# A hybrid encoder layer on one core: retention heads with a shared sample bank and one norm chain, a staged opening

## The chip, the cores and the metric

The kernel runs on one core of one Trainium2 chip. The time is the device time of one execution in microseconds (us), as the median of three runs. A profile of one execution, taken by the hardware profiler, stands beside it.

## What is computed

One inference step of a post-norm encoder layer for 512 frames of a new stream (prompt) and 8 running streams of 16 frames each (sample): 640 rows of width 1024 in all, in float32. The reference, cut to what matters:

```python
def layer(x, pos, conv_buf, S0, ...):
    x = layer_norm(ALPHA * x + 0.5 * swiglu(x, ffn1_w_up, ffn1_w_down), ln1_g, ln1_b)
    h, new_buf, S_new = mixer(x, pos, conv_buf, S0, w_in, conv_w, w_conv_br, w_ret_br, w_out)
    x = layer_norm(ALPHA * x + h, ln2_g, ln2_b)
    x = layer_norm(ALPHA * x + 0.5 * swiglu(x, ffn2_w_up, ffn2_w_down), ln3_g, ln3_b)

def mixer(...):
    cb, cc, ch, q, k, v, g, gc, gr = jnp.split(x @ w_in, offsets, axis=-1)
    yc, new_buf = short_conv(cc * ch, conv_buf, conv_w)
    y_conv = (cb * yc) @ w_conv_br
    o, S_new = retention_seq(rotary(q), rotary(k) * RET_DK ** -0.5, v, S0)   # 4 heads, 256 x 512
    o = (o - mean) * rsqrt(var + GN_EPS)                                      # per head and row
    y_ret = (o * silu(g)) @ w_ret_br
    return (sigmoid(gc) * y_conv + sigmoid(gr) * y_ret) @ w_out, new_buf, S_new

def retention_block(q, k, v, S, lg):
    intra = einsum('bhlm,bmhe->blhe', einsum('blhd,bmhd->bhlm', q, k) * decay, v)
    cross = einsum('blhd,bhde->blhe', q, S) * cross_dec
    S_new = exp(lg * L) * S + einsum('blhd,blhe->bhde', k_dec, v)
    return intra + cross, S_new
```

The outputs are the rows y of both groups, the last two rows of the convolution's input, and the new retention states. The prompt starts from a zero state; each of the eight sample streams has a state of its own in each head.

## The kernel before

**Numbers.** A float32 operand is kept as two parts in a shorter format (fp32r), high and low (`xh` and `xl`, `wh` and `wl`), and a product is three products of parts: high with low, low with high, high with high (`mm3`, the helper `mm` at L834). Weights come as chunks of 128 x 1024 (512 KB). SP issues the load of a raw chunk (L582); the high part is either a second load on GpSimd's queue (`high`, L721) or a copy by ScalarE (L1407), and GpSimd subtracts the two for the low part (`low`, L733). The large products of both FFNs and of the input projection use sums of quarters of x (`t32`, split into `th` and `tl`), which the vector engine makes (`x_sum`, its last two at L1903 and L1906).

**Order.** First FFN, norm, input projection, convolution, four heads, output product, norm, second FFN, last norm. On each engine the instructions are issued in the order in which the kernel's text writes them out for that engine, and the engines meet at counting semaphores. PSUM has eight banks, used in turn: TensorE counts full banks (`psum_full`), the engines that empty them count free ones (`psum_free`). Both are running counts, so a wait on a bank is a wait on everything counted before it. In a head the banks have fixed places `U_V` to `U_S0` behind its first, `u0`, 62 in all; place n stands in the same bank as n - 8.

**The opening.** SP and ScalarE load the first weight chunk in two halves and x in eight pieces (half of the rows, two blocks of 128 of the depth; `X_PIECES`). TensorE runs 24 dummy products on `ones` (`idle_products`) and then four plain units (`unit_of_chunk`, L898), each a chunk with both halves of x: 2 x 8 x 3 = 48 products of 128 x 320. ScalarE makes the high parts (`first_hi_part`), the vector engine the low parts (`first_low_part`, L2348). Two plain tiles follow, each with a sigmoid on ScalarE (`window`, L1449) and products with the part `hl` of the hidden rows on the vector engine (`plain_tile`).

**A head.** TensorE (`head`, L1306): values (5 banks), keys and queries, scores of the prompt and of the sample (four banks, `U_SC` = 10; the vector engine multiplies each by the decay, `decayed`, and the last of them frees all four). Then the samples. The eight states come in two groups of four streams. The first group's 16 products with `state` (`cross`, L1288) and eight plain products of the values `vs` with the sample's scores give one bank; the second group's, in a bank of its own, come much later. Between them: 30 value products of the prompt, one plain unit (the last of the head's gate), and 16 transposes of the normed rows `on` (L1267). Behind the second group come two banks with the prompt's new state (24 products, `U_SP`), eight transposes of the sample's rows, four products with the masked keys (`state_products`, L1277) and the products of the branch (`U_OUT`), for which TensorE asks four free banks. SP loads the second group's states after the first group has been read and then the swish rows of the gate (`head_loads`, L671, L675, L678).

The vector engine in a head (L2395): decays and splits, statistics of five banks (L2444), the roots with ScalarE (`inv_root`, L2172, L1555), `normalise` (L2371), the swish halves, then by turns `gated(n)` (bank times swish, into `ogt`) and `gated_lo(n)` (the low part `ogl`, once ScalarE has made the high part `ogh`). Between these stand the statistics, the root and the norm of a sixth bank, the second sample group (L2468 ff.), the two copies `sp` of the prompt's new state (L2483) and two small gated products for the sample. New states follow (`new_state`, L2496), and the copies of the branch (L2505).

**The last FFN** begins with two plain tiles. Beside the first, the vector engine makes the four sums of x, the first before `plain_tile(0)` and three inside it; the low part `hl` of the tile comes behind them.

Of the kernel before, what the change touches and what calls it, by code (L numbers as in the profile page):

```python
# [7 lines left out]
D = 1024  # L8
# [19 lines left out]
IDLE_START = 24  # L28
# [5 lines left out]
NSPL = 3  # L34
FFN_CHUNKS = 4 + FT
# [6 lines left out]
HEAD_BANKS = 62  # L42
# [3 lines left out]
EXTRA_SLOT = {SECOND - 1: NSPL, SECOND: NSPL,  # L46
              LAST - OUT_PARTS + 1: NSPL, LAST - OUT_PARTS + 2: NSPL + 1, LAST + 1: NSPL, CHUNKS - 1: NSPL}
# [34 lines left out]
def slot_of(c):  # L82

    return SLOTS[c]
# [11 lines left out]
BY_ACT = VALUES_BY_ACT + OUT_BY_ACT  # L96


def loads_of_slot(c):

    return sum(SLOTS[e] == SLOTS[c] for e in range(c + 1))
# [160 lines left out]
T_LOW_ORDER = [(0, 1, 2, 3) if stage == 1 else (0, 2, 1, 3) for stage in range(3)]  # L262
# [36 lines left out]
def build_layer(nc, a):  # L299
# [3 lines left out]
    with ctx:  # L303
# [6 lines left out]

        z = sb("z", [128, TT, D])
# [83 lines left out]
        qx = hm.take("qx", [128, 2, 144])  # L395
# [4 lines left out]
        vs = hm.take("vs", [128, DV])  # L400
# [10 lines left out]
        sc = hm.take("sc", [128, 1424])  # L411
        rot = Region(rot_at).take("rot", [128, 2, NT])
        on = Region(hm.at).take("on", [128, 5, DV])
# [3 lines left out]
        sch, scl = hm.take("sch", [128, 1280], f32r), hm.take("scl", [128, 1280], f32r)  # L417
# [21 lines left out]

        def w_raw(s):  # L440
            return raw[:, s, :] if s < NSPL else raw_x[s - NSPL][:, :]
# [4 lines left out]
        def w_lo(s):  # L446
            return wl[:, s, :] if s < NSPL else wl_x[s - NSPL][:, :]

        ps = ctx.enter_context(nc.psum_tensor("ps", [128, 8, 512], f32))
# [5 lines left out]
        first_half_loaded = sem("first_half_loaded")  # L455
        first_hi, first_low, hi_made = sem("first_hi"), sem("first_low"), sem("hi_made")
# [11 lines left out]
        consts_in, z_in, ln_in, table_in, rope_in, cache_in = (  # L468
            sem(n) for n in ("consts_in", "z_in", "ln_in", "table_in", "rope_in", "cache_in"))
# [57 lines left out]
        def dram_state(t, group, slot, i):  # L527
            return a[t][4 * group + slot, bass.ds(i, 1)].rearrange("o (k p) e -> p (o k) e", p=128)
# [11 lines left out]
        def gated_parts(n):  # L540


            dp, pt = (n // 2, n % 2) if n < 4 else (n - 4, None)
            dvs = slice(2 * dp, 2 * dp + 2)
            if n < 4:
                def part(t):
# [3 lines left out]
            at = 1024 if n == 4 else 0  # L550
            return (ogh[:, dvs, NP:NT], ogl[:, dvs, NP:NT],
                    ogt[:, at:at + 256].rearrange("p (k r) -> p k r", k=2), sg[:, dvs, NP:NT])


        U_V, U_K, U_SC, U_O0, U_OP, U_G, U_T = 0, 5, 10, 14, 15, 19, 21
# [2153 lines left out]
```

## Time and profile before

| | |
|---|---|
| median of three runs | 1793.21 us (1792.37 to 1793.37) |
| profiled execution, its own time | 1791.84 us |
| its span, first to last instruction | 1790.0 us |
| granted TensorE clock, mean over the span | 0.999 |
| ScalarE, GpSimd busy | 653.7 us (37%), 543.7 us (30%) |
| data moved | 283.65 MB, mean 158 GB/s |

"Busy" is the time in which an engine has an instruction under way. A row of the timeline gives the start, the time from the first start to the last end of a run of like instructions, the engine, the line of the kernel, the operation with its output and inputs, the shapes and the count; in brackets stands the idle time ahead of it and what ended it. Successive products overlap, so what one adds to the time is read from start to start.

### The profile page before, as it was taken

Reading aid. Unit: us, or ns where it says so; the run is one execution under the profiler, and the core shown is the slowest. Engines: PE = TensorE matmul, PEld = TensorE weight load, DVE = VectorE, ACT = ScalarE, POOL = GpSimd, SP = SyncE. Lnnn points to the kernel's source line nnn. Section 1 sums busy time; section 2 is a strip of 40 time slices with the busy share of each in tenths; the row PEclk is TensorE's granted clock in tenths of the full one; section 3 lists DMA queues with packets and bytes.
Section 4 is the critical chain, followed back from the end, with each engine's and each line's share of the span. In section 5 each row is a group of like instructions: output and inputs, shape, how many; then the busy total and the mean of one; then the engine's idle time right before and its main releaser. Section 6 shows DMA issues by size and latency. Waiting matters only on the chain. (4 is left out here: it accounts for less than half of the span.)

```text
span 1790.0 us, 26961 instructions
## 1 busy us (share of the span) xinstructions
PE 1777.0 (99%) x10852; PEld 1655.1 (92%) x10852; DVE 1292.6 (72%) x1701; ACT 653.7 (37%) x1111; POOL 543.7 (30%) x357
## 2 busy tenths in 40 slices
PE   9999999999999999999999999999999999999998
PEld 9989899898999999999997979798888989899897
DVE  7958485678788787776267777777867968485676
ACT  5425243243545454544106050514224325242343
POOL 2424232242232222121341323232243323233331
PEclk9999999999999999999999999999999999999999
DMA  7442423334443343422774948576964442424223
GB/s 273 130 141 71 142 71 130 127 97 177 147 148 127 113 133 99 142 88 94 268 237 140 332 175 300 208 275 217 346 252 147 129 146 91 130 73 139 88 90 106
DMA packets 87531, 283.65 MB, mean 158 GB/s; under 512 B 8689, under 2 KB 9073, under 8 KB 87153
## 3 DMA queue, kind: packets, MB, share of 16 engines
q1 hardware_dynamic: 47664, 171.79, 29.5%
q10 hardware_dynamic: 25200, 57.19, 8.9%
q0 software_dynamic: 14544, 52.96, 8.7%
q8 instruction: 86, 1.41, 0.3%
q14 instruction: 37, 0.30, 0.1%
HBM read 240.68 MB, written 42.28 MB: 158 GB/s over the span
## 5 line engine op out<-in xcount | busy, mean ns | idle before, releaser
L834 PE MATMUL ps<-th,wql 128*128 128x320 f32 x1136 | 350.9, 309 | 0.0
L834 PE MATMUL ps<-th,wqh 128*128 128x320 f32 x1136 | 350.7, 309 | 0.0
L834 PE MATMUL ps<-tl,wqh 128*128 128x320 f32 x1136 | 350.1, 308 | 0.0
L733 POOL TENSOR_TENSOR wl<-raw,wh 128x1024 fp32r<-128x1024 f32 x100 | 256.1, 2562 | 105.6 <-DMA wh<-in_weights 70.0
L1407 ACT ACTIVATE pu<-ps 128x320 f32<-128x320 f32 x213 | 93.3, 438 | 521.9 <-PE ps L834 521.8
L1859 DVE TENSOR_TENSOR wql<-qraw,wqh 128x512 fp32r<-128x512 f32 x213 | 263.2, 1235 | 17.3 <-ACT wqh L1407 17.1
L834 PE MATMUL ps<-xl,wqh 128*128 128x320 f32 x852 | 262.7, 308 | 0.0
L834 PE MATMUL ps<-xh,wqh 128*128 128x320 f32 x852 | 262.6, 308 | 0.0
L834 PE MATMUL ps<-xh,wql 128*128 128x320 f32 x852 | 262.5, 308 | 0.0
L746 POOL TENSOR_TENSOR quad_s<-qraw 128x512 f32<-128x512 f32 x71 | 93.8, 1322 | 474.7 <-DVE wql L1859 421.7
L1859 DVE TENSOR_TENSOR wql<-quad_s,wqh 128x512 fp32r<-128x512 f32 (+1 forms) x213 | 193.9, 910 | 44.9 <-ACT wqh L1407 44.1
L834 PEld LDWEIGHTS ps<-tl,wqh 128*128 128x128 f32 x1136 | 213.3, 188 | 0.4
L834 PEld LDWEIGHTS ps<-th,wql 128*128 128x128 f32 x1136 | 213.2, 188 | 0.4
L834 PEld LDWEIGHTS ps<-th,wqh 128*128 128x128 f32 x1136 | 213.2, 188 | 0.0
L721 POOL DMA_DIRECT2D wh<-in_weights x94 | 52.8, 562 | 508.9 <-PE ps L834 409.4
L1407 ACT ACTIVATE wqh<-quad_s 128x512 fp32r<-128x512 f32 (+1 forms) x213 | 163.8, 769 | 50.3 <-PE ps L834 50.2
L834 PE MATMUL ps<-wh,hl 128*128 128x512 f32 x420 | 164.5, 392 | 2.4 <-DVE hl L1859 1.9
L834 PE MATMUL ps<-wh,hh 128*128 128x512 f32 x420 | 163.8, 390 | 0.0
L834 PE MATMUL ps<-wl,hh 128*128 128x512 f32 x420 | 163.7, 390 | 0.0
L834 PEld LDWEIGHTS ps<-xh,wql 128*128 128x128 f32 x852 | 159.9, 188 | 0.6 <-issue 0.2
L834 PEld LDWEIGHTS ps<-xl,wqh 128*128 128x128 f32 x852 | 159.9, 188 | 0.4
L834 PEld LDWEIGHTS ps<-xh,wqh 128*128 128x128 f32 x852 | 160.0, 188 | 0.0
(233 smaller groups left out, 3462.0 us busy)
## 6 DMA issues: line engine op xcount, KB each, us to landing
qraw<-in_quads SPq DMA_DIRECT2D x142, 512.0 KB, 3.6
raw<-in_weights SPq DMA_DIRECT2D x103, 512.0 KB, 3.8
wh<-in_weights POOLq DMA_DIRECT2D x94, 512.0 KB, 5.4
state<-in_state_ret ACTq DMA_DIRECT2D x32, 512.0 KB, 6.7
out_ret_sample<-state ACTq DMA_DIRECT2D x32, 512.0 KB, 4.3
state<-in_state_ret SPq DMA_DIRECT2D x16, 512.0 KB, 5.4
qk_scratch<-ctp SPq DMA_DIRECT2D x8, 640.0 KB, 5.6
swish_scratch<-ctp SPq DMA_DIRECT2D x6, 640.0 KB, 3.0
```

Of the source, the lines that this page charges most:

```text
L721: pool.dma_start(w_hi(r), a["weights"][c]).then_inc(hi_loaded[r], 16)
L733: pool.tensor_tensor(w_lo(r), w_raw(r), w_hi(r).bitcast(f32), ALU.subtract).then_inc(chunk_split, 1)
L746: pool.tensor_tensor(qs[:, 0, :], qraw[:, c0, 512:1024], qraw[:, c1, 512:1024], ALU.add).then_inc(pool_sums, 1)
L834: ins = nc.tensor.matmul(out, lhs, rhs, start=start, stop=stop, skip_group_check=adds)
L1407: return nc.scalar.activation(out, in_, ACT.Copy, **kw)
L1859: return V.tensor_tensor(out, x, y, op)
```

## The change

**Opening.** The first four weight chunks are loaded from an array of their own, arranged on the host by blocks of the depth (`opening`, `load_first`): six loads in place of five. The vector engine makes the high part of the first quarter itself. TensorE runs 16 dummy products instead of 24, then the first products of units 0 and 1 in a hand-written order, then all four units block by block over the first half of x, then over the second half (`opening_units`). ScalarE touches its copy function before x is in. The rows z for the residual are issued earlier by ScalarE, the last two tiles of them later, with a semaphore of their own. The first plain tile's low parts of x stand behind the second tile.

**Heads.** One sample bank (`U_OS` = 18) takes both groups. The first group's state products start it, after waiting for the last score bank; one triple product of scores and sample values takes the place of the sixteen plain ones, and `vs` goes; the value products follow, and behind them the second group's state products. Then the unit, 16 transposes of the prompt's rows and four of the sample's. Each group now takes every other stream. There is one norm chain for five banks. `HEAD_BANKS` is 60. SP issues the second group's states on a semaphore of their own (`state_crossed`). On the vector engine there are five gated products; the copies `sp` stand behind the last low part.

**Last FFN.** One of the sums of x moves ahead of `plain_tile(0)`; ScalarE makes the high part of two chunks, one ahead of each of the first two `plain_hi`.

**Last norm.** The deviations of the later tiles are asked for ahead of the sums of the first half.

The core of the diff:

```diff
-IDLE_START = 24
+IDLE_START = 16
-HEAD_BANKS = 62
+HEAD_BANKS = 60
+DOWN_BY_ACT = [LAST + FIRST_UNITS, LAST + FIRST_UNITS + 1]
-BY_ACT = VALUES_BY_ACT + OUT_BY_ACT
+BY_ACT = VALUES_BY_ACT + OUT_BY_ACT + DOWN_BY_ACT
-        U_V, U_K, U_SC, U_O0, U_OP, U_G, U_T = 0, 5, 10, 14, 15, 19, 21
-        U_O1, U_SP, U_T5, U_S1A, U_OUT, U_S1B, U_S0 = 25, 26, 28, 30, 34, 38, 54
+        U_V, U_K, U_SC, U_OP, U_OS, U_G, U_T, U_T5 = 0, 5, 10, 14, 18, 19, 21, 25
+        U_SP, U_S1A, U_OUT, U_S1B, U_S0 = 26, 28, 32, 36, 52
...
# SP, opening
                     load_x(0)
                     load_x(1)
+                    load_first(sync, 2)
+                    load_x(2)
+                    load_first(sync, 3)
                     load_x(3)
-                    load_x(5)
-                    load_x(7)
-                    ck.add()
+                    load_first(sync, 4)
+                    for n in range(KT // 2, len(X_PIECES)):
+                        load_x(n)
+                    ck.add(FIRST_UNITS)
...
# SP, head_loads
-                sync.wait_ge(psum_full, HEADS_BANKS + i * HEAD_BANKS + U_O0 + 1)
+                sync.wait_ge(state_crossed, i + 1)
...
+                sync.wait_ge(psum_full, HEADS_BANKS + i * HEAD_BANKS + U_OP + 1)
                 sync.wait_ge(packed, i * 24 + 12)
                 sync.dma_start(sg[:, 0:SWISH_TILES, :], a["swish"][i]).then_inc(swish_in, 16)
...
# TensorE, opening
+            def opening_units():
...
+                pe.wait_ge(lead_hi, 1)
+                pe.wait_ge(act_done, 1)
+                for k in range(2):
+                    products(0, 0, k, ((0, 0),))
...
+                for n, (j, us) in enumerate(FIRST_PARTS):
+                    if n < 2:
+                        continue
+                    pe.wait_ge(x_ready, j + 1)
+                    pe.wait_ge(first_low, n + 1)
+                    for u in us:
+                        for k in range(2 * j, 2 * j + 2):
+                            products(u, 0, k, all_three)
+                for u in range(FIRST_UNITS):
+                    ck.add()
+                    for k in range(KT):
+                        if u == 0 and k % 2 == 0:
+                            pe.wait_ge(x_ready, KT // 2 + k // 2 + 1)
+                        last = products(u, 1, k, all_three)
+                    last.then_inc(psum_full, 2)
...
# TensorE, cross and head
                 for d in range(2):
                     for bb in range(4):
-                        s = 16 * (4 * group + bb)
-                        mm(ps[32 * bb:32 * bb + 32, b, :], qx[:, d, s:s + 32], cols(d, DV, state[:, bb, :]),
-                           d == 0, False)
-                if group == 0:
-                    pe.wait_ge(psum_free, bk(U_O0 - (U_O0 + 1)))
-                for bb in range(4):
-                    s = SC0[4] + 16 * (4 * group + bb)
-                    last = mm(ps[32 * bb:32 * bb + 32, b, :], sc[:, s:s + 32], vs[:, :], False, True)
-                last.then_inc(psum_full, 1)
+                        rows = slice(32 * bb, 32 * bb + 32)
+                        last = mm(ps[rows, b, :], qx[:, 2 * group + d, rows], cols(d, DV, state[:, bb, :]),
+                                  (group, d) == (0, 0), True, adds=(group, d) != (0, 0))
+                last.then_inc(psum_full if group else state_crossed, 1)
+                return b
...
-                cross(0, i)
+                pe.wait_ge(psum_free, bk(U_OS - U_OP + 1 - 8))
+                samples = cross(0, i)
                 head_wait()
+                c = slice(SC0[4], SC0[4] + 128)
+                mm3(ps[:, samples, :], (sch[:, c], scl[:, c]), (v4[0][:, :], v4[1][:, :]), False, True, True)
...
+                assert bk.at - u0 == U_OS
+                assert cross(1, i) == samples
+                bk.add()
                 assert bk.at - u0 == U_G
                 unit_of_chunk()
...
# VectorE, head
-                for c in range(5):
+                for c in range(TT):
                     banks.append(full())
                     step(V.bn_stats(stats[:, c, 0:6], ps[:, banks[c], :]))
...
                 gated(3)
-                b5 = full()
-                step(V.bn_stats(stats[:, 5, 0:6], ps[:, b5, :]))
                 gated_lo(2)
                 after()
-                V.memset(rt[:, 3, 5:6], 0.0)
-                step(V.bn_aggr(mv[:, 5, :], stats[:, 5, 0:6]))
-                after()
-                ask_root(5, 6, GN_EPS)
+                gated(4)
                 gated_lo(3)
                 signal_head()
-                inv_of_root(5, 6)
-                normalise(b5, 5, on5[:, :])
                 if i:
                     dve.wait_ge(sp_out, i * 16)
+                dve.wait_ge(psum_free, bk())
+                gated_lo(4)
+                signal_head()
                 for d in range(2):
                     b = full()
                     V.tensor_copy(sp[:, d, :], ps[:, b, :]).then_inc(psum_free, 1)
-                gated(4)
-                gated(5)
-                gated_lo(4)
-                gated_lo(5)
-                signal_head()
...
# last FFN
                     x_sum(2, 0)
+                    x_sum(2, 1)
                     plain_tile(0, sums_inside=True)
...
                     x_hi_parts(2, range(1))
+                    chunk_hi_part(DOWN_BY_ACT[0])
                 plain_hi(2 * ffn)
                 if ffn:
                     x_hi_parts(2, range(1, 4))
+                    chunk_hi_part(DOWN_BY_ACT[1])
```

## Rows read from the trace of the kernel before

**Rows 1.** Page, part 1: busy us, share of the span, instructions of each engine.
```profile
PE 1777.0 (99%) x10852; PEld 1655.1 (92%) x10852; DVE 1292.6 (72%) x1701; ACT 653.7 (37%) x1111; POOL 543.7 (30%) x357
```
**Rows 2.** Timeline of TensorE in the first head (start us, us, instruction).
```profile
953.74 1.92 PE L834 MATMUL ps<-state,qx 128*32 128x512 f32 x16
955.48 1.04 PE L834 MATMUL ps<-vs,sc 128*32 128x512 f32 x8
956.46 0.50 PE L834 MATMUL ps<-vh,scl 128*128 128x512 f32 x1
...
963.41 0.31 PE L834 MATMUL ps<-xh,wl 128*128 128x320 f32 x1
...
970.45 1.91 PE L1267 MATMUL ps<-ident,on 128*128 128x128 f32 x16
972.29 1.92 PE L834 MATMUL ps<-state,qx 128*32 128x512 f32 x16
...
975.00 0.50 PE L834 MATMUL ps<-vh,knl 128*128 128x512 f32 x1
...
980.69 1.09 PE L1267 MATMUL ps<-ident,on 128*128 128x128 f32 x8
...
982.60 0.38 PE L834 MATMUL ps<-ogh,wl 128*128 128x320 f32 x1
```
**Rows 3.** Timeline of the vector engine in the same head.
```profile
953.74 0.81 DVE L1859 TENSOR_TENSOR sc<-ps,ht 128x256 f32<-128x256 f32 x3
...
966.35 3.68 DVE L2371 TENSOR_SCALAR on<-ps,mv,rt 128x512 f32<-128x512 f32 x5
...
972.97 1.60 DVE L1859 TENSOR_TENSOR ogl<-ogt,ogh 128x512 fp32r<-128x512 f32 x1 [0.17 <-ACT ogh L1407]
...
975.21 0.68 DVE L1859 TENSOR_TENSOR ogl<-ogt,ogh 128x512 fp32r<-128x512 f32 x1
...
980.55 1.28 DVE L2483 COPY sp<-ps 128x512 f32<-128x512 f32 x2
```
**Rows 4.** Timeline of the opening, TensorE and ScalarE.
```profile
1.26 6.07 PE L834 MATMUL ps<-ones 128*128 128x320 f32 x24 [1.26 <-DVE ones L2353]
7.18 0.39 PE L834 MATMUL ps<-xh,wl 128*128 128x320 f32 x1
...
36.52 0.39 PE L834 MATMUL ps<-wh,hl 128*128 128x512 f32 x1
...
39.59 0.50 PE L834 MATMUL ps<-wh,hl 128*128 128x512 f32 x1 [0.17 <-DVE sig L1859]
...
3.54 1.28 ACT L1407 ACT_TABLE_LOAD   x1 [3.54 <-issue]
```
**Rows 5.** Timeline of the last FFN's start, TensorE and the vector engine.
```profile
1383.42 0.51 PE L834 MATMUL ps<-wh,hl 128*128 128x512 f32 x1 [1.48 <-DVE hl L1859]
...
1387.31 0.50 PE L834 MATMUL ps<-wh,hl 128*128 128x512 f32 x1 [0.20 <-POOL wl L733]
...
1378.95 1.49 DVE L1906 SCALAR_TENSOR_TENSOR t<-t,xin 128x1280 f32<-128x1280 f32 x1
1380.47 2.89 DVE L1859 TENSOR_TENSOR hl<-h,hh 128x640 fp32r<-128x640 f32 x1
```
**Rows 6.** Timeline of SP's queue in the first head.
```profile
956.59 1.92 SPq L675 DMA_DIRECT2D state<-in_state_ret  x4
```
**Rows 7.** State loads issued by SP in heads 1 and 2, four each: landing.
```profile
DMA to landing us min/median/max: 3.6/5.0/6.2
...
DMA to landing us min/median/max: 4.5/5.8/7.1
```
**Rows 8.** Windows of the opening: busy by engine, PE clock, DMA share, GB/s last.
```profile
7.00:8.00 1.00, 1.00 (x9) 0.92 (x7) 1.00 (x3) 0.59 (x1) 0.00 (x0) 1.00 1.04 410
```
**Rows 9.** Timeline of GpSimd in the first head.
```profile
971.62 2.39 POOL L733 TENSOR_TENSOR wl<-raw,wh 128x1024 fp32r<-128x1024 f32 x1
```
**Rows 10.** Tile view of `ones`: durations in ns (minimum, median, maximum).
```profile
L834 PE MATMUL ps<-ones x24: 307/468/633, 1.3 to 7.0; 128*128 128x320 f32 x24
```

More of the change, by code:

```diff
@@ L261 @@
 T_HIGH_ORDER = (0, 2, 1, 3)
-T_LOW_ORDER = [(0, 1, 2, 3) if stage == 1 else (0, 2, 1, 3) for stage in range(3)]
+T_AT = [(0, 1, 2, 3), (0, 1, 2, 3), (0, 1, 3, 2)]
+T_LOW_ORDER = [(0, 2, 1, 3) if stage == 2 else (0, 1, 2, 3) for stage in range(3)]
 def lows_of_x(stage, t):
@@ L447, in w_lo, with first_part, staged_part, load_of_part @@
             return wl[:, s, :] if s < NSPL else wl_x[s - NSPL][:, :]
+        def first_part(plain, beside, n):
+            j, us = FIRST_PARTS[n]
+            c = slice(256 * j, 256 * j + 256)
+            if us == (FIRST_UNITS - 1,):
+                return beside[2][:, c]
+            return plain[:, us[0], c] if len(us) == 1 else plain[:, us[0]:us[-1] + 1, c]
+        def staged_part(n):
+            j, us = FIRST_PARTS[n]
+            return opening[:, j, us[0], :] if len(us) == 1 else opening[:, j, us[0]:us[-1] + 1, :]
+        def load_of_part(n):
+            j, us = FIRST_PARTS[n]
+            return next(m for m, (i, u0, u1) in enumerate(FIRST_LOADS) if i == j and u0 <= us[0] < u1)
         ps = ctx.enter_context(nc.psum_tensor("ps", [128, 8, 512], f32))
@@ L1144, in ffn @@
                     idle_products(IDLE_START, 0)
-                for u in range(FIRST_UNITS if first else 0):
-                    unit_of_chunk(x_wait=x_piece if u == 0 else None)
+                    opening_units()
                 n = 0 if first else QUAD_START[2]
@@ L1605, in _ @@
                 result(copy(xh[:, f, c], x_first[:, half, f, :]))
-                if n == 0:
-                    first_hi_part(0, slice(0, D // 2))
-                    first_hi_part(0, slice(D // 2, D))
-            first_hi_part(1)
-            first_hi_part(2)
+                for part, (j, us) in enumerate(FIRST_PARTS):
+                    if part and (half, j) == (0, n):
+                        first_hi_part(part)
+            act.dma_start(z[:, 0:PT - 1, :], a["x_prompt"][0:NP - 128, :].rearrange("(t p) d -> p t d", p=128)
+                          ).then_inc(z_in, 16)
             ffn(0)
@@ L1891, in x_sum @@
                 b11, b12, b21, b22 = (quarter(k, half) for k in (0, 4) for half in range(2))
[L1892 removed]
+                n1, n2, t3, t4 = (four(t32[:, at, :]) for at in T_AT[stage])
                 t0 = 4 * stage
```

247 lines of the change are left out of this document (138 added, 109 removed).

## The prediction

> **What bounds the kernel now.** I read the page first: TensorE is busy for 99% of the span [rows 1], so the time is the length of TensorE's own instruction stream, a short lead before it and a short tail behind it. An edit can then only act in two ways: it changes how long the stream is, or it opens or closes a gap in it. So the rest is read from the order of time on TensorE and, where a gap might open, from the engine that would release it. The one kind of gap that is easy to miss is a wait for a PSUM bank, since banks are freed by a running count (`psum_free`): a bank counts as free only when everything counted before it is done too.
>
> In a head, the reader should see in [rows 2] that TensorE runs without a gap from the last score product (953.74) to the first branch product (982.60), 28.86 us. In [rows 3] the vector engine empties the last of those banks with two copies (1.28 from 980.55), and two small gated products then release the branch. In the opening TensorE passes the time with 24 dummy products, starts at 7.18 and is through four units at 36.52 [rows 4]. In the last FFN it stands still twice, 1.48 and 0.20 us by the idle column, the first from 1381.94 on [rows 5].
>
> **What a head loses and gains on TensorE.** Removed: the eight plain products `vs` x `sc` of each group, 956.46 - 955.48 = 0.98 [rows 2], and as much for the second group (972.29 to 975.00 is 2.71 for its state and plain products, 953.74 to 956.46 was 2.72). Added: one triple product of the samples. Thirty products of that form take 963.41 - 956.46 = 6.95, 0.23 each with 0.1 for the first, so three take 0.69. Removed: four transposes, at 1.84 for 16 (970.45 to 972.29) 0.46. With 0.1 each for the changes of form around the triple and around the second group the stream gets shorter by 1.96 - 0.79 + 0.46 - 0.1 = about 1.6 us per head, 6.2 us in four. Were there no waits, that would be the answer for the heads. Three waits answer it.
>
> *Wait A, the shared bank.* The sample bank is bank U_OS = 18 of the head, the same PSUM bank as the first score bank (10). The first state products now wait for `psum_free` of u0+11, and the four score banks are counted together, by the last `decayed`. That is the end of the three products at 953.74, 0.81 long [rows 3]: 954.55, and about 0.07 for the signal. TensorE would start at 954.62 in place of 953.74: 0.88 per head. Bounds 0.8 to 1.0, since the vector engine works without a pause up to there. Queued behind the wait is all of TensorE, and SP's state loads.
>
> *Wait B, the second group's states.* They are loaded into the same buffer after the first group's products have read it, and SP issues them now when `state_crossed` comes, 1.92 after their start: 956.54, so at the same 956.6 as before [rows 6]. The four issues take 1.92, the last starts 1.44 behind the first, and it landed 6.2 (head 1) to 7.1 (head 2) later [rows 7]: at 964.2 to 965.1. Before, the products wanted them at 972.29. Now they stand behind the value products: 954.62 + 1.74 (16 state products) + 0.79 (the triple) + 6.85 (30 value products) = 964.0. So the cover of 8 us is gone and the wait is 0.2 to 1.2, mean 0.65. Bounds: nothing, and 2.4 more if the swish load (960 KB, queued right behind on SP) shares the engines evenly with them at the 410 GB/s of [rows 8].
>
> *Wait C, the branch.* From the end of the unit (T; 970.45 before) everything on the vector engine keeps its place: the first low part at T+2.52. It takes 1.60 where the next of its shape takes 0.68, because GpSimd's subtraction runs from T+1.17 to T+3.56 [rows 3, 9]; as both start from T they meet again. Without the sixth norm's statistics and its chain of small operations, with a fifth gated product of the full 512, and with the two `sp` copies now *behind* the last low part, I get by adding durations: third low part T+6.1, fifth gated product T+6.8, fourth low T+7.4, fifth low T+8.25, copies T+9.0 to T+10.28. The branch takes four banks and so asks for `psum_free` u0+28, which both copies must have given. TensorE itself is there after 20 transposes (2.3), 24 products (975.00 to 980.69, 5.69) and four key products (980.69 to 982.60 less eight transposes, 0.99) [rows 2]: T+9.0. It starts at T+10.35, a wait of 1.35. Before it was T+12.15, and TensorE's stream, not the copies, set it. Bounds: nothing, if the chain of low parts runs tighter, to 2.0, if ScalarE's high parts come late.
>
> The norm chain gets no term: its normalising ends at 966.35 + 3.68 = 970.03 [rows 3], before T, and stands 1.9 us better afterwards, since the sample's transposes come last. ScalarE loses the copy `vs` and one square root with its table load, and must load the table in each head ahead of the five-tile root; it has finished its packing by then. If that cover were gone it would cost up to 1.28 per head, the table load of [rows 4].
>
> Sum of a head: T = 964.0 + 0.65 + 1.84 (second group, with 0.1 for the change of form) + 7.04 (unit, 963.41 to 970.45) = 973.53, branch at 983.88 in place of 982.60. **+1.28 us per head, +5.1 us in four.**
>
> **The opening.** Sixteen dummy products in place of 24 end near 5.5: the 24 took 5.92, most of them at the lower clock (durations from 633 down to 307 ns, so both levels of 1.2 and 2.4 GHz occur) [rows 4, 10]. For the first real product the vector engine makes the first quarter of the weights itself, about 0.3 behind its landing, and ScalarE's table load of 1.28, which ended at 4.82 [rows 4], is pulled ahead of the wait for x: x is split by 5.4 and the first product goes at 5.53. Then 192 products at 0.147 (a unit's 48 take 7.04, above) are 28.2, some four still at the lower level 0.5, and 0.1 for one wait on the second row block, whose 512 KB land by 7 at 410 GB/s [rows 8]; x pieces come later on SP behind three such loads, but each row block gives TensorE 3.5 us of work and costs 2.1 us of transfer. End near 34.3 in place of 36.52 [rows 4]: -2.2. The stall at 39.59 (0.17 idle, 0.3 start to start, the second plain tile behind two subtractions) goes, since these now stand behind it: **-2.5**. Bounds: nothing to -3.0. ScalarE issues z early and its last two tiles late; the vector engine asks for those near 45, they are issued near 36. The fourth chunk sits in z's place, so nothing else queues for a slot.
>
> The Trainium skill, "TensorE: Matmul & The Clock Gate", Part 1, says that the array starts at half clock and that activity releases it, which speaks against cutting dummy products. Here the real products take their place without a pause, so by the rule too the time is only that of the products that run at the lower level; were TensorE to pause there and all of the first block's 24 products run at 1.2 GHz, the sum would be 2.4 us worse.
>
> **The last FFN.** TensorE waits for the low part of h, which the vector engine starts only at 1380.47 behind three sums of 1.49, and which takes 2.89 beside GpSimd [rows 5]. One sum moves into an idle stretch, the signal to ScalarE goes out 1.5 earlier, and GpSimd splits that chunk behind ScalarE's copy, sooner than behind a load of its own. The low part then starts near 1379.0 and is done at 1381.0 (it meets less of GpSimd), before 1381.94. What is late next: the second plain tile's bank, and the second of ScalarE's copies; I leave 0.2 for them. Of 1.7 us, 1.5 goes. **-1.5**, bounds -1.7 to +0.5 (ScalarE's two new copies stand in front of the sigmoids).
>
> The Trainium skill, "GPSIMD Engine Reference", 1. Specifications, says that its SBUF interfaces are shared with VectorE when an instruction there has two SBUF inputs. The 1.60 against 0.68 above agrees; by it the rule would slow two sums here and leave 0.5 of the stall.
>
> **Sum.** +5.1 - 2.5 - 1.5 = +1.1 on the profiled span of 1790.0. The median of the runs, 1793.2, lies 3.2 above the span, so 1794.3. The last norm's moved chain fills 0.4 us of idling but the same work follows: no term.
>
> **Rivals.** *Covered chain:* wait C does not occur, because the vector engine gets through before T+9.0. Against it: it would have to save 1.35 us, and before that chain shows almost no idling: 0.17 ahead of the first low part [rows 3]. For it: several of its operations may overlap more closely once the sixth norm is gone. A head is then 0.07 faster, and the time is 1794.3 - 4 x 1.35 = 1788.9. *Late states:* the four state blocks land another 1.0 us later in every head (the even sharing above would be 2.4). It decides from the fourth block's landing 0.65 us later than now, where it leaves the band: time 1798.3. For it: the swish load is issued right behind. Against: in four heads the fourth block was within 0.9 us. *No opening:* the staged weights land later than the old ones did and TensorE starts near 7 again, or it pauses at the lower clock: 1796.8.
>
> **Chances.** Forecast 0.50; covered chain 0.27; late states 0.16; no opening 0.07. 0.2% is 3.6 us, about what a measurement of this kernel can tell from no change. Faster 0.27 (the first rival), same 0.53 (the forecast and half of the last), slower 0.20. The forecast's own range is 1791 to 1797; with the rivals 1787.5 to 1798.5.
>
> **What would show it.** Right: the first state products some 0.9 behind the last score product with the wait put on `sc`; a wait on the state load of 0.2 to 1.2 in front of the second group; the first branch product right behind the second `sp` copy; 20 transposes in each head; first real product near 5.5 and unit four at 34.3. Wrong: the branch starting at T+9.0, the second group without a wait, or TensorE's first real product after 6.5.

## The result and the profile after

| us | before | changed kernel |
|---|---|---|
| median of 8 runs each | 1792.39 | 1796.56 |
| lowest to highest | 1791.93 to 1793.37 | 1795.58 to 1799.45 |
| profiled execution, its own time | 1791.84 | 1795.99 |
| its span | 1790.0 | 1794.2 |

The ratio is 1.0025, with a 95% interval of 1.0016 to 1.0034: 4.2 us slower by medians and by spans. The forecast was +1.1 us and "within 0.2%"; the measured time is inside the range of 1787.5 to 1798.5, but at 0.25% it is on the slower side of the 0.2% line, to which a chance of 0.20 had been given.

The page, part 1, answers to [rows 1]. TensorE's work did shrink, by 8.1 us, and the span grew:

```profile
PE 1768.9 (99%) x10776; PEld 1651.6 (92%) x10776; DVE 1284.1 (72%) x1666; ACT 652.9 (36%) x1106; POOL 546.9 (30%) x355
```

The view of TensorE's waits of the changed kernel (waited for: us in total, times, longest) has three entries of four times each, one per head, that the kernel before does not have:

```profile
PE ps L867 <- issue: 6.7, 4, 1.7
PE ps L867 <- DMA state<-in_state_ret: 3.8, 4, 1.2
PE ps L867 <- DVE sc L1928: 3.2, 4, 0.8
```

The last is wait A, the middle one wait B, the first wait C. Timeline of TensorE in the first head, which answers to [rows 2]:

```profile
952.15 1.92 PE L867 MATMUL ps<-state,qx 128*32 128x512 f32 x16 [0.80 <-DVE sc L1928]
...
954.80 0.40 PE L867 MATMUL ps<-vh,scl 128*128 128x512 f32 x1
...
962.49 1.92 PE L867 MATMUL ps<-state,qx 128*32 128x512 f32 x16 [0.70 <-DMA state<-in_state_ret]
...
971.48 2.34 PE L1343 MATMUL ps<-ident,on 128*128 128x128 f32 x20
...
979.16 1.07 PE L867 MATMUL ps<-vp,km 128*128 128x512 f32 x4
...
981.88 0.39 PE L867 MATMUL ps<-ogh,wl 128*128 128x320 f32 x1 [1.65 <-issue]
```

From the first state product to the branch this is 29.73 us where [rows 2] had 28.86, and 0.87 of wait A lies ahead of it. "issue" names no releaser for the 1.65, so it is read from the vector engine, whose second copy of the new state ends at 981.78, 0.10 ahead of the branch (answers to [rows 3]):

```profile
979.76 0.69 DVE L1928 TENSOR_TENSOR ogl<-ogt,ogh 128x512 fp32r<-128x512 f32 x1
980.49 0.69 DVE L2560 COPY sp<-ps 128x512 f32<-128x512 f32 x1
980.52 0.06 DVE L2457 MEMSET rt<- 128x1 f32 x1
981.10 0.68 DVE L2560 COPY sp<-ps 128x512 f32<-128x512 f32 x1
```

Opening and last FFN, TensorE and then the vector engine (answer to [rows 4, 5]):

```profile
1.26 3.90 PE L867 MATMUL ps<-ones 128*128 128x320 f32 x16 [1.26 <-DVE ones L2433]
5.61 0.53 PE L867 MATMUL ps<-xh,wh 128*128 128x320 f32 x2 [0.45 <-ACT xh L1481]
...
34.42 0.39 PE L867 MATMUL ps<-wh,hl 128*128 128x512 f32 x1
...
37.16 0.39 PE L867 MATMUL ps<-wh,hl 128*128 128x512 f32 x1
...
1387.58 0.50 PE L867 MATMUL ps<-wh,hl 128*128 128x512 f32 x1
...
1383.08 3.58 DVE L1977 SCALAR_TENSOR_TENSOR t<-t,xin 128x1280 f32<-128x1280 f32 x1
1386.70 0.83 DVE L1928 TENSOR_TENSOR hl<-h,hh 128x640 fp32r<-128x640 f32 x1
```

The row at 37.16 is the second plain tile's first product, 39.59 in [rows 4]; from its second product on the lead is 2.54.

Laid side by side instruction by instruction, the two TensorE timelines give the account. The changed kernel is 2.46 us ahead when the first head's scores begin (the opening), 5.59 behind at the last head's branch (the heads: +8.05), 4.16 behind at the last FFN's first plain tile (-1.43). There the second stall of 0.20 goes, a new one of 0.24 comes ahead of the next large product, and one of 0.38 at 1684.54 goes; the end is at +4.2.

### The profile page after: what moved, and what is told of

Same layout as the page of the kernel before. It is cut to its first block, busy times and chain, and to the rows that moved or that the text cites. A ratio compares the mean times of both kernels' runs of the same rounds, so it can differ in the third digit from the quotient of the medians.

```text
span 1794.2 us, 26794 instructions
## 1 busy us (share of the span) xinstructions
PE 1768.9 (99%) x10776; PEld 1651.6 (92%) x10776; DVE 1284.1 (72%) x1666; ACT 652.9 (36%) x1106; POOL 546.9 (30%) x355
## 4 chain that ended last, share of the span: by engine, by line
PE 93%; DVE 3%; DMA 2%; issue 1%; ACT 1%; SPq 0%; DVEq 0%; ACTq 0%
PE ps L867 92%; DMA state<-in_state_ret 2%; PE ps L1343 1%; DVE xl L1928 0%; SPq L709 0%; DVE z L2343 0%; DMA opening<-in_opening 0%; DVE sc L1928 0%; PE ps L1252 0%; DVE scl L1928 0%; ACT xh L1481 0%; ACT t L1867 0%; DVE t L1977 0%; DVE y L2378 0%; DVE tl L1928 0%
```

## The experiments

Each is a small edit, of the changed kernel unless it says otherwise. All ratios are to the kernel before, run beside it.

| run | median us | ratio, 95% interval |
|---|---|---|
| e1 score banks freed apart | 1793.57 | 1.0006 (0.9997 to 1.0014) |
| e2 new state copied by ScalarE | 1791.31 | 0.9988 (0.9980 to 0.9997) |
| e3 swish load later | 1796.35 | 1.0022 (1.0013 to 1.0031) |
| e4 two states by GpSimd | 1808.31 | 1.0088 (1.0073 to 1.0104) |
| e5 heads undone | 1788.45 | 0.9979 (0.9970 to 0.9988) |
| e6 two states by ScalarE | 1796.94 | 1.0028 (1.0016 to 1.0040) |
| e7 e1, e2 and e6 | 1790.53 | 0.9983 (0.9975 to 0.9992) |
| e8 before, 16 dummies | 1792.61 | 1.0000 (0.9991 to 1.0009) |
| e9 e1, e2, early states | 1782.97 | 0.9946 (0.9933 to 0.9958) |
| e10 early states alone | 1791.98 | 0.9997 (0.9988 to 1.0006) |
| e11 24 dummies | 1797.50 | 1.0033 (1.0021 to 1.0045) |
| e12 no copies by ScalarE | 1795.83 | 1.0018 (1.0009 to 1.0028) |

### e1: the score banks freed apart (wait A)

```diff
                 act_result(TT)
-                V.memset(mv[:, TT, 0:1], 0.0).then_inc(psum_free, TT)
                 after()
+                V.memset(mv[:, TT, 0:1], 0.0).then_inc(psum_free, TT + 2)
...
-                decayed(4, 384, 128, HT_M).then_inc(psum_free, 4)
+                decayed(4, 384, 128, HT_M).then_inc(psum_free, 2)
```

> One part of the changed heads is altered: the first two score banks are counted free with the key banks, when their own products with the decay are done, and no longer by the last of the four. If wait A is the counting (theory), the 0.80 idle in front of the first state products goes in all four heads. What is late next is the low part of the sample's scores: it ends 0.25 behind the moment at which the triple product would then want it, so 0.25 of the 0.87 comes back there. Net -0.6 per head, -2.5 us against the changed kernel: 1794.1. Waits B and C keep their size, since SP's loads move with the products. Rival (the products really wait for the scores' data, not for the count): the idle stays at 0.80 and the time at 1796.6.

Measured: 3.0 us less than the changed kernel. The 0.80 is gone in all heads, so it was the running count and not the data. The later memset cost 0.16 per head at the scores, which was not expected (it frees the key banks too). Wait B had a sum of 3.5 for 3.8, spread otherwise: 0.39, 0.78, 1.84 and 0.50.

### e2: the new state's copies on ScalarE (wait C)

```diff
 # VectorE, head
-                for d in range(2):
-                    b = full()
-                    V.tensor_copy(sp[:, d, :], ps[:, b, :]).then_inc(psum_free, 1)
+                bk.add(2)
+                dve.wait_ge(psum_free, bk())
 # ScalarE, head
                 gated_hi(3)
-                gated_hi(4)
+                act.wait_ge(psum_free, bk(1))
+                bk.add(1)
+                for d in range(2):
+                    b = full()
+                    copy(sp[:, d, :], ps[:, b, :]).then_inc(psum_free, 1)
+                hi, _, tmp, _ = gated_parts(4)
+                result(copy(hi, tmp))
```

> The two copies of the prompt's new state move from the end of the vector engine's chain to ScalarE, ahead of its fifth high part. If wait C is these two copies behind the last low part (theory), the branch's first product no longer starts at T+10.4 (T: end of the unit) but when TensorE gets there, T+9.0 to T+9.1, and the 1.65 to 1.71 idle goes: -1.35 per head, -5.4 us, 1791.2. Late next is the second copy on ScalarE, which can end only 0.6 after the 24 products (T+8.8), so up to 0.1 may stay. Rival (the branch waits for the low parts themselves): the start stays behind the fourth low part's signal, T+9.0 or later by what ScalarE's two copies add to the fifth, T+10 and 1795.

Measured: 1791.31 for 1791.2. The entry "issue: 6.7" is gone from TensorE's waits; that the branch waited for the two copies is shown: in the first head it starts at T+8.73. The match of the time is partly luck: the waits C that went were 6.7 us in all, not the 5.4 of the expectation, and the third head took a part of that back. Timeline of TensorE there, and the windows view of the same stretch (busy time by engine, then the granted clock, the DMA share and GB/s):

```profile
1150.90 3.25 PE L867 MATMUL ps<-state,qx 128*32 128x512 f32 x16 [2.71 <-DMA state<-in_state_ret]
```
```profile
1148.00:1150.00 2.00, 0.19 (x1) 0.00 (x0) 0.70 (x1) 0.52 (x1) 0.00 (x0) 1.00 1.07 430
1150.00:1152.00 2.00, 1.10 (x8) 0.46 (x12) 0.00 (x0) 0.00 (x0) 0.00 (x0) 0.55 0.53 218
1152.00:1154.00 2.00, 2.00 (x12) 0.23 (x4) 0.00 (x0) 0.00 (x0) 0.00 (x0) 0.60 0.02 8
1154.00:1156.00 2.00, 2.00 (x17) 1.93 (x14) 1.44 (x9) 0.21 (x1) 0.00 (x0) 1.00 0.00 0
```

Wait B was 2.71 here, and the 16 products behind it took 3.25 instead of 1.92, at a granted clock of 0.55 to 0.60, the lower of the two levels (1.2 GHz): the wait costs another 1.3 us in products at the lower clock.

### e3, e4, e6: what wait B is made of

```diff
 # e3
-                sync.wait_ge(psum_full, HEADS_BANKS + i * HEAD_BANKS + U_OP + 1)
+                sync.wait_ge(psum_full, HEADS_BANKS + i * HEAD_BANKS + U_OP + 3)
 # e4 and e6: SP issues slots 0 and 1 only; GpSimd (e4) or ScalarE (e6) the others
-                for slot in range(4):
+                for slot in range(2):
...
                 pack(vp, 1, v4[1])
+                act.wait_ge(state_crossed, i + 1)
+                for slot in range(2, 4):
+                    act.dma_start(state[:, slot, :].rearrange("p (k e) -> p k e", k=2),
+                                  dram_state("state_ret", 1, slot, i)).then_inc(state_in[slot], 16)
```

> SP issues the swish load of each head only when the third value tile of the prompt is full, about 3 us later, so that its 960 KB no longer stand right behind the four state loads. If the state loads share the transfer engines with it (the 'late states' of the prediction), the last landing falls from 6.8 to 7.2 us to about 5.5 and the wait B (0.70, 0.81, 1.13, 1.19 idle) goes: -0.8 per head, -3.3 us. If it is their own issue and transfer (theory: four issues take 1.44 to the last, 2 MB in all at some 400 GB/s are 5.2 us from the first to the last byte), the landing changes by less than 0.3 and the time by less than 1 us: 1796.

> Two of the four loads of the second group's states are issued by GpSimd, which is idle there, at the same moment as SP issues the other two. If the serial issue on SP sets the last landing (each issue holds the queue 0.47), the last issue comes 0.9 earlier and wait B falls by 0.7 to 0.9 in each head: -3 us, 1793.5. If the 2 MB themselves set it (transfer engines full), the last landing stays within 0.2 and so does the wait: 1796.5.

> The changed kernel with two of the four state loads of the second group issued by ScalarE between two of its packing copies instead of by SP. GpSimd's issues took 0.74 each and landed 6.9 to 9.0 later, which hid the question; ScalarE's issue takes about as long as SP's. If the serial issue sets the last landing (theory), the fourth issue starts 0.9 earlier, wait B falls by 0.5 to 0.9 in each head, and the stretched issue of head 2 can strike two loads only: -3 us, 1793.5. If the transfer of 2 MB sets it, the wait stays within 0.3: 1796. ScalarE stands still 1.2 and issues for 0.9; its root is asked 4 us behind its packing, so this costs nothing.

e3: the swish load started 3 us later (959.34) and the time did not move. The fourth block landed a little sooner behind its issue (6.3 and 6.5 for 6.8 and 7.2 in the first and last head), which is more than the 0.3 that the theory allowed; the waits 0.28, 0.82, 2.11 and 0.48 sum to 3.7 as before. Outside the third head that is 1.58 for 2.70, but e12, whose heads are those of the changed kernel, has 1.90 there (0.59, 0.72 and 0.59), so much of it is scatter between executions. In e10 the swish load is issued only at 963.83, behind the last landing, and the four loads of the first head still land 8.1 behind their first issue, for 8.2 in the changed kernel. So the "late states" rival, with its sharing, is not shown to be what made B larger than forecast. In the third head one of SP's four issues took 1.44 instead of 0.47; it took 1.25 in the changed kernel and 2.54 in e1. What stretches it stays open.

e4: 12 us worse, which neither side of the expectation had. GpSimd's two issues took 0.74 each and landed 6.9 and 9.0 us later in the first head, so this run cannot tell issue from volume; wait B was 2.46, 2.75, 1.19 and 2.94. In three of the four heads the 16 products took 3.34 to 3.50, and the windows there show a granted clock of 0.50 to 0.66.

e6 was to settle it, and my expectation missed. The fourth issue came 0.95 earlier, and the longest landing grew: 7.6 to 8.1 in place of 6.4 to 7.2. Waits 0.60, 0.59, 1.06, 0.67; the time is that of the changed kernel. Tile view of e6, first head, SP's two loads and ScalarE's:

```profile
DMA to landing us min/median/max: 4.7/6.0/7.2
...
DMA to landing us min/median/max: 5.2/6.4/7.6
```

The windows view of the changed kernel points to the reason (last three columns: clock, DMA share, GB/s), and the tile view of SP's four loads there has their landings:

```profile
954.00:956.00 2.00, 2.00 (x13) 1.65 (x10) 1.90 (x7) 1.91 (x4) 0.00 (x0) 1.00 0.40 57
956.00:958.00 2.00, 2.00 (x11) 1.65 (x9) 1.77 (x4) 1.89 (x5) 0.00 (x0) 1.00 0.93 302
958.00:960.00 2.00, 2.00 (x10) 1.69 (x9) 0.70 (x1) 1.88 (x6) 0.00 (x0) 1.00 1.05 399
960.00:962.00 2.00, 1.79 (x8) 1.13 (x7) 0.18 (x1) 1.96 (x3) 0.00 (x0) 1.00 1.07 413
...
DMA to landing us min/median/max: 4.2/5.5/6.8
```

In these windows the transfer engines need some 2 us from the first issue at 954.14 to get going and then move about 400 GB/s. The first block lands 4.2 behind its issue, at 958.31, and the other three follow at 1.35 us each, 512 KB at some 390 GB/s: 962.35. TensorE wants the states some 9.6 us behind its first state product, near 961.7. In e6, with the fourth issue 0.95 earlier, the last landing is still 8.1 behind the first issue in the first head, for 8.2: the volume asked for at the crossing sets the wait, not the queue that issues it. (Where an issue was stretched, in the third head of e1 and e2, the last landing came 9.5 and 10.2 behind the first issue.) The Trainium skill, "DMA: Bandwidth & Descriptors", Specifications, gives 435 GB/s as the ceiling of the fabric; the 399 and 413 of these windows agree.

### e5: the heads undone

The heads of the kernel before, with the changed kernel's opening, last FFN and last norm.

> The changed kernel with the four heads as they were before: only the opening, the last FFN's start and the last norm are changed. If the heads alone lose the time (theory: the opening gives 2.5, the last FFN 1.4 less 0.3 at its first quad, the heads take 8), this is 1792.6 - 3.7 = 1788.9, faster than both kernels. Rival (the opening's gain is given back later, at the first norm or in a stall of the first FFN): 1791 to 1792.6, with a new idle stretch of over 1 us ahead of 940.

Measured: 1788.45 for 1788.9, faster than both kernels. Against the kernel before, its TensorE is 2.3 to 2.6 us ahead from the opening through all heads and 3.66 ahead after the last FFN's start. So the whole loss is the heads', and nothing of the opening is given back ahead of them.

### e7: all three, with e6's loads

e1 (with a memset of its own for the two banks), e2 and e6 in one kernel.

> The changed kernel with all three waits treated: the first two score banks counted free on their own (without the 0.16 that this cost at the scores in the first try), the two copies of the new state on ScalarE, two state loads issued by ScalarE. The sum of the parts: 0.87 less 0.25 for the samples' low part, 1.35, and 0.6 of wait B, 2.6 per head: 1796.6 - 10.3 = 1786.3, faster than the kernel before by 0.35%. If the waits only hand over to one another (rival: the branch, started sooner, waits for the fifth low part or ScalarE is late with its packing), 1789 or more.

Measured: 1790.53, 4 us above the expectation and in the range of the rival, though not by the hand-over that the rival named. Waits A and C are gone; for A, 0.24 remains (the low part of the sample's scores). Wait B grew to 5.9 in all: 1.85, 0.30, 3.37, 0.36. It grew in two heads alone: there the last landing came 9.2 and 10.7 behind its issue, where the other two heads have 7.7 and e6 has 7.6 to 8.1. No issue was stretched in these two, so what held the landings stays open. The profiled execution is also the slowest of the eleven (1791.54; the fastest took 1787.57). The third head again:

```profile
1151.55 3.24 PE L867 MATMUL ps<-state,qx 128*32 128x512 f32 x16 [3.37 <-DMA state<-in_state_ret]
```

### e8 and e11: the dummy products

`IDLE_START` is 16 in the kernel before (e8), 24 in the changed kernel (e11).

> The kernel before with 16 dummy products in place of 24 and nothing else. The dummies end near 5.2, but its weights and x are ready only for a first product at 7.2. So the start stays at 7.2 (theory: the staged loads, not the fewer dummies, are what brings the first product forward to 5.6), and TensorE pauses 2 us. A pause of 2.7 us in a head (second experiment) was followed by 16 products that took 3.25 instead of 1.92 with a granted clock of 0.55 to 0.60, so here too the first products should run at 1.2 GHz: +1 to +3 us, 1794.5. Rival (the pause is too short for the clock, or the products start earlier): 1792.6 or less.

> The changed kernel with 24 dummy products again. They end near 7.2, so the first product starts at 7.2 instead of 5.61; the first products then run at the full clock and without waiting for staged parts, which gives back 0.5: +1.0 us, 1797.6. That puts 1.0 of the opening's 2.5 to starting earlier at all, and the rest to the order that waits less for x and weights. Rival (the clock matters more than the start): 1796 or less.

e8: the first product came at 7.01, so fewer dummies alone bring only 0.17 of the 1.57 forward. The rest comes from the other parts of the changed opening (staged loads, the first high part by the vector engine, ScalarE's earlier table load); no run tells these apart. Six products ran at full pace; a second idle stretch of 0.31 followed, and from 8.82 to 11.75 the products came 0.27 apart. Timeline and windows of e8:

```profile
7.01 0.38 PE L834 MATMUL ps<-xh,wl 128*128 128x320 f32 x1 [1.42 <-DVE wl L1859]
...
9.09 0.47 PE L834 MATMUL ps<-xh,wh 128*128 128x320 f32 x1
```
```profile
8.00:10.00 2.00, 1.69 (x7) 1.56 (x7) 1.48 (x3) 1.60 (x3) 0.00 (x0) 0.63 1.05 403
10.00:12.00 2.00, 2.00 (x10) 2.00 (x9) 1.94 (x3) 1.69 (x3) 0.00 (x0) 0.52 1.03 404
```

In the profiled execution that cost 0.5 us by the second plain tile (and 1.4 by the end of the span, with a new stall of 0.64 at 41.59 behind GpSimd's split); the median did not move, so the +1 to +3 missed. The Trainium skill, "TensorE: Matmul & The Clock Gate", Part 1, says that the array is throttled by default and that activity releases it; the windows agree, with 0.52 and 0.63 behind an idle stretch here and 0.50 to 0.66 in e2, e4 and e7.

e11: the first product at 7.42, and 1.15 us later than in the changed kernel by the end of the first blocks, for an expected 1.0; the median went up by 0.9. (Its profiled execution had one more stall, 1.65 at 107.5, which e1 and e4 show too and the changed kernel's does not.) So 1.15 of the opening's 2.5 us go with the fewer dummies and the earlier start; the rest goes with the staged loads and the order that waits less, which no run tells apart.

### e9 and e10: half of the states loaded ahead (wait B)

```diff
+        early = [Region(hm.at).take("early0", [128, 2 * DV]), Region(km_at).take("early1", [128, 2 * DV])]
         sg = hm.take("sg", [128, 4, NT])
...
 # SP, head_loads
+                sync.wait_ge(psum_full, HEADS_BANKS + i * HEAD_BANKS)
+                sync.wait_ge(head_ready, 4 * i + 1)
+                for slot in range(2):
+                    sync.dma_start(early[slot].rearrange("p (k e) -> p k e", k=2),
+                                   dram_state("state_ret", 1, slot, i)).then_inc(early_in[slot], 16)
                 sync.wait_ge(state_crossed, i + 1)
-                for slot in range(4):
+                for slot in (2, 3, 0, 1):
...
-                sync.wait_ge(psum_full, HEADS_BANKS + i * HEAD_BANKS + U_OP + 1)
+                sync.wait_ge(psum_full, HEADS_BANKS + i * HEAD_BANKS + U_OS + 1)
 # TensorE, cross
-                    pe.wait_ge(state_in[bb], i * 48 + 16 * (group + 1))
+                    if group and bb < 2:
+                        pe.wait_ge(early_in[bb], 16 * (i + 1))
+                    else:
+                        pe.wait_ge(state_in[bb], i * 48 + 16 * (group + 1))
...
+                        last = mm(ps[rows, b, :], qx[:, 2 * group + d, rows], cols(d, DV, early[bb] if group and bb < 2 else state[:, bb, :]),
```

That is e10; e9 adds the score banks of e7 and the copies of e2.

> The changed kernel with the early load of two states alone. Theory: the idle in front of the second group (0.70, 0.81, 1.13, 1.19) goes in all heads, waits A (0.80) and C (1.7) stay as they are: -1.0 per head, 1792.5. It also tells whether the scatter of the changed kernel's runs (1795.6 to 1799.5, where the kernel before has 1791.9 to 1793.4) comes from this wait: if so, it falls to about 1.5 us. Rival (something else holds the second group): idle and time as before, 1796.6.

> All three waits treated in another way. Score banks and the new state's copies as in the seventh experiment; of the second group's states, two (1 MB of the 2 MB) are loaded for the products ahead of everything, into space that is dead then (the swish tiles and the masked keys), and again into their own place behind the other two for the update; the swish load waits until TensorE has read them. If wait B is the transfer of what is asked for only at the crossing (theory, after the sixth experiment), the last critical landing is that of the second load, some 5.5 after the crossing, 1.5 ahead of TensorE even with the 0.87 of wait A gone: no idle in front of the second group, also in the third head, and no stretch at the lower clock. Heads of 28.86 - 1.6 + 0.25 (low part of the samples) = 27.5 us for this stretch, against 30.9 in the changed kernel: 1796.6 - 13 = 1783.5. Rival (the extra 1 MB or the later swish load collides: the gated products wait for it): over 1787.

e10: 1791.98 for 1792.5. Wait B is gone from every head, A and C stand as they were:

```profile
PE ps L875 <- issue: 6.7, 4, 1.7
...
PE ps L875 <- DVE sc L1939: 3.2, 4, 0.8
```

e9: 1782.97 for 1783.5, 9.4 us faster than the kernel before and 13.6 faster than the changed one. Of the three waits there remains, in TensorE's waits, what stands behind A:

```profile
PE ps L875 <- DVE scl L1945: 0.9, 4, 0.2
```

Timeline of TensorE, first head:

```profile
951.05 1.92 PE L875 MATMUL ps<-state,qx 128*32 128x512 f32 x16
...
969.90 2.34 PE L1351 MATMUL ps<-ident,on 128*128 128x128 f32 x20
...
978.63 0.39 PE L875 MATMUL ps<-ogh,wl 128*128 128x320 f32 x1
```

27.58 us to the branch, 8.73 of them behind the unit: this is what the change of the heads is worth once its waits are gone, 1.28 us per head. The runs of e9 and e10 lie within 0.43 and 0.49 us of one another, where the changed kernel's spread over 3.9; but those of e5, which has no wait B, spread over 4.7, so what scatters stays open.

### e12: the last FFN without ScalarE's copies

`DOWN_BY_ACT` and its two `chunk_hi_part` calls are taken out; the moved sum stays.

> The changed kernel without ScalarE's two chunk copies in the last FFN (GpSimd's queue loads these high parts again); the sum that moved stays moved. In the changed kernel the last sum took 3.58 in place of 1.49, because GpSimd's split, started early by ScalarE's copy, runs beside it, and the low part was done 0.05 ahead of TensorE. Theory: with the split late again the sum takes 1.49, the low part is done some 2 us ahead, no stall comes back: the same time, 1796.6, and the second plain tile waits 0.2 for the split. So the moved sum alone is worth the 1.4. Rival (the copies are what helps): the 1.4 stall is back, 1798.

Both were wrong. The stall came back by less than half. Timeline of TensorE, of the vector engine and of GpSimd in e12, and last GpSimd's row of the changed kernel:

```profile
1387.50 0.49 PE L867 MATMUL ps<-wh,hl 128*128 128x512 f32 x1 [0.65 <-DVE hl L1926]
...
1382.42 1.49 DVE L1975 SCALAR_TENSOR_TENSOR t<-t,xin 128x1280 f32<-128x1280 f32 x1
1383.95 3.50 DVE L1926 TENSOR_TENSOR hl<-h,hh 128x640 fp32r<-128x640 f32 x1
...
1384.33 2.42 POOL L768 TENSOR_TENSOR wl<-raw,wh 128x1024 fp32r<-128x1024 f32 x1
...
1381.80 3.52 POOL L768 TENSOR_TENSOR wl<-raw,wh 128x1024 fp32r<-128x1024 f32 x1 [11.28 <-ACT wh L1481]
```

The sum took its 1.49 again, but now the low part met GpSimd's split (from 1384.33, 2.42 long) and took 3.50. One operation of two SBUF inputs pays about 2.1 to 2.7 us for the split, whichever meets it: the sum in the changed kernel (3.58), the low part here and in the kernel before (2.89 in [rows 5]). In these rows it ends its own plain time or a little less behind the end of GpSimd's instruction: 0.7 behind 1386.75 here, 1.3 behind 1385.32 in the changed kernel. The Trainium skill, "GPSIMD Engine Reference", 1. Specifications, says that these interfaces are shared; the trace agrees. The moved sum is worth some 0.8 of the 1.4 and the copies the rest, but the time of the whole did not get worse (0.7 less, inside the scatter). The new stall of 0.24 ahead of the next large product was gone: TensorE leads the changed kernel by 0.08 at the first plain tile and by 0.85 past the place of that stall.

## Why the prediction was right and where it was wrong

**The account of a head.** Mean of the four, from the waits view and the timelines:

| term, us per head | forecast | measured |
|---|---|---|
| TensorE's own stream | -1.6 | -1.5 |
| wait A, shared bank | +0.88 | +0.87 |
| wait B, second group's states | +0.65 | +0.96 |
| wait C, branch behind the copies | +1.35 | +1.68 |
| sum | +1.28 | +2.01 |

The first row is e9's 27.58 less the idle 0.23, against 28.86. (The forecast's listed terms add up to 1.53; the 1.6 is what its path from product to product gives. Its 953.74 is the first state product and not the last score product; the 28.86 is the same stretch.) All three waits came where the prediction put them, each with the releaser that it named (for wait C the profile names none; e2 shows it), and e1, e2 and e10 took them away one by one. The mechanism held; the sum was 0.73 per head, 2.9 us in all, too small, and that is nearly the whole difference between +1.1 and +4.2. That 1796.56 still lies in the forecast's own 1791 to 1797 is luck of the base: the kernel before measured 1792.39 beside it, not the 1793.2 from which the range was counted. As a difference, +4.2 lies outside the forecast's own -2.2 to +3.8 and inside the -5.7 to +5.3 with the rivals.

- **Wait A** was right to 0.01. That the low part of the sample's scores stands close behind it stands first in e1's expectation, and e9 shows it with 0.23; nothing hung on it here.
- **Wait B** is mis-sized: 3.83 us of idling in four heads for 2.6. The fourth block landed 8.2, 8.3, 8.6 and 8.7 behind the first issue, where 1.44 and the landings of [rows 7] gave 7.6 to 8.5, and TensorE started 0.14 behind each landing, which the forecast left out. The prediction counted the landing from the last issue, as if the issue mattered; e6 shows that the 2 MB do. The size scatters: e11 and e12, with the same heads, have 3.2 and 3.4. The "late states" rival, 1.0 more in every head, did not come, and e3 does not show its cause.
- **Wait C** is the other mis-sized term, 1.68 for 1.35: the branch started at T+10.40 for a forecast T+10.35, so the vector engine's chain was costed right. The cover was not: TensorE alone is there at T+8.73 (e2 and e9), not at T+9.0. The 20 transposes (2.10 in e9 for 2.3) and the 24 products (5.57 for 5.69) were read too long. The "covered chain" rival fell with it: the chain would have had to save 1.7.
- **The opening** gave 2.54 by the second plain tile for 2.5, first product at 5.61 for 5.53, unit four through at 34.42 for 34.3. No clock loss followed the fewer dummies: from 5.97 on the products come 0.15 apart, as real ones took the dummies' place. e8 shows the loss where they don't.
- **The last FFN** gave 1.43 for 1.5, by a narrower margin than forecast: the low part was done at 1387.53, 0.05 ahead of TensorE and not 0.9, because the sum beside GpSimd took 3.58. Of the small stalls further on, one of 0.24 came and two (0.20 and 0.38) went, which left the sum as it was.
- **The chances.** All three waits lay within their bounds, but each stands in the sum four times: 0.3 more in two of them is 2.4 us, and from the forecast to the slower side of the 0.2% line it was only 2.5. The 0.50 for the band around the forecast was too much for terms with such bounds.

## What to carry to other kernels

Where a buffer or a bank is shared to save work, write down for each running count who else is counted in it, and which bank is emptied last: wait A was a count that closed late (0.8 us per head), wait C two banks emptied late, and moving 1.3 us of copies per head to an idle engine won 5.3 us, where all the products saved in the heads are worth 6.0. In this kernel a load that was asked for only when its buffer came free cost its whole volume at the rate of the engines; splitting the issue over queues did not help, halving the volume asked for at that point did. When one of several waits is removed, read the next one again in a trace: in e7 wait B was 3.0 us longer than in e6, in two heads and for a reason that stays open.

## What was not expected of the hardware

- Idle stretches within the heads were followed by a lower granted clock. Behind 2.71 idle (e2) and 3.37 (e7) the windows show 0.50 to 0.64, and 16 products took 3.24 to 3.25 for 1.92; behind 2.46, 2.75 and 2.94 (e4) they took 3.34 to 3.50; behind 2.11 (e3) they took 1.92. In e8, six products at full pace and a second idle stretch of 0.31 stood between the idle 1.42 and the lower clock.
- One of SP's four issues of the same loads took 1.25 to 2.54 in place of 0.47, in the third head of the changed kernel, e1, e2, e3, e4, e10 and e12; in e6 it was one of ScalarE's there, with 1.59. In the other heads of these traces none of these loads did, and in e7, e9 and e11 none in any head; with the heads of the kernel before, e8 had one of 1.09 in the second. ScalarE's own state loads show such issues in the kernel before too (1.59 at 1002.47).
- A state load issued by GpSimd cost 0.74 to issue and landed 6.9 and 9.0 later in the first head of e4, where SP's two landed 3.9 and 5.4 later.
- A vector operation beside GpSimd's subtraction took 3.50 for 0.83 and 3.58 for 1.49: it ended only 0.7 and 1.3 behind the subtraction.
